# Encoder block in two parts: bf16 copies of three weights stored to DRAM by the first part and read by the second

## The edit

Three DRAM scratch tensors hold bf16 copies. In part 0 SyncE stores them from SBUF: `w_in` in one DMA at slot 12 of the attention stage, one `w_up` tile (1 MB) and one pair of `w_down` tiles (0.5 MB) in each of row tiles 2 to 12 of the feed-forward. In part 1 GpSimd loads the copies, with no change of type, in rows of 1024 elements (2 KB) for `w_up` and `w_down` and of 2048 elements (4 KB) for `w_in`; before, the rows of `w_up` had 256 elements. Part 1 has one DMA where it had two for each `w_up` tile and each pair of `w_down` tiles, and one where it had eight for `w_in`. The places of the loads in GpSimd's program stay as they are. `w_ada`, `w_out`, `w_pool` and all loads of part 0 are untouched.

```diff
--- before.py
+++ after.py
@@ -408,6 +408,9 @@
     i2_d = din("i2", [2, 2])
 
     gate_d = [nc.dram_tensor("gate%d" % i, [2, D], F32, kind="Internal").ap() for i in range(2)]
+    win_s = nc.dram_tensor("win_s", [8, 128, 2048], BF16, kind="Internal").ap()
+    wup_s = nc.dram_tensor("wup_s", [11, 4, 128, 1024], BF16, kind="Internal").ap()
+    wdn_s = nc.dram_tensor("wdn_s", [11, 2, 128, 1024], BF16, kind="Internal").ap()
     x1_d = [nc.dram_tensor("x1_%d" % i, [2048, D], F32, kind="Internal").ap() for i in range(2)]
 
     wada_v = wada_d.rearrange("(kc p) e -> p kc e", p=128)
@@ -500,6 +503,8 @@
         h2T = abf(64, [8, 2050])
         wup2 = [abf(o, [8, 512]) for o in (32, 40, 48, 56, 8, 16, 24, 142.25, 192.75, 0, 166.75)]
         wdn_u = [abf(97 + 2 * j, [1024]) for j in range(NJ)]
+        wup4 = [w.rearrange("p (g k) e -> p g (k e)", k=2) for w in wup2]
+        wdn2 = [abf(97 + 4 * m, [2, 1024]) for m in range(11)]
         G = abf(150.75, [GSLOTS, 256])
         cg = [af32(162.75 + i, [256]) for i in range(3)]
         cv = [af32(174.75 + i, [256]) for i in range(3)]
@@ -586,6 +591,9 @@
 
         l_wup = [sem("l_wup%d" % m) for m in range(11)]
         l_wdn = [sem("l_wdn%d" % j) for j in range(NJ)]
+        st_win = sem("st_win")
+        st_wup = sem("st_wup")
+        st_wdn = sem("st_wdn")
         a_sq2 = sem("a_sq2")
         a_ln2 = sem("a_ln2")
         a_rstd2 = sem("a_rstd2")
@@ -794,7 +802,7 @@
                 last_t = -1
                 for t in range(len(GROUPS[part][0])):
                     transposes(t)
-                pe.wait_ge(l_win, 128 * (part + 1))
+                pe.wait_ge(l_win, 128 + 16 * part)
                 last = Slot()
                 for si, sl in enumerate(slots):
                     tail = si - base[-1]
@@ -891,7 +899,7 @@
                         grp, j = i // NJ, i % NJ
                         st_ = i % 3
                         if grp == 0:
-                            pe.wait_ge(l_wup[j // 2], 32 * (part + 1))
+                            pe.wait_ge(l_wup[j // 2], 32 + 16 * part)
                         if i >= 3:
                             pe.wait_ge(d_tap, 2 * (f0 + i - 2))
                         for which in range(2):
@@ -907,8 +915,10 @@
                         if tt == 0:
                             pe.wait_ge(g_G, f0 + NJ * grp + 2 * qq + 2)
                         for j in (2 * qq, 2 * qq + 1):
-                            if ev == 0:
-                                pe.wait_ge(l_wdn[j], 16 * (part + 1))
+                            if ev == 0 and part == 0:
+                                pe.wait_ge(l_wdn[j], 16)
+                            elif ev == 0 and j % 2 == 0:
+                                pe.wait_ge(l_wdn[j], 32)
                             for h2 in range(2):
                                 if j == 0 and ev > 0:
                                     pe.wait_ge(d_dn, e0 + 2 * ev - 1 + h2)
@@ -1360,6 +1370,13 @@
             load_win()
             pool.wait_ge(stage, 4)
 
+            def reload_win():
+                pool.wait_ge(st_win, 16)
+                pool.dma_start(out=win, in_=win_s.rearrange("k p e -> p k e")).then_inc(l_win, 16)
+
+            def reload_up(m):
+                pool.dma_start(out=wup4[m], in_=wup_s[m].rearrange("g p e -> p g e")).then_inc(l_wup[m], 16)
+
             def load_up(m):
                 pool.dma_start(out=wup2[m][:, :, 0:256],
                                in_=wup_v[:, :, m * 256:(m + 1) * 256]).then_inc(l_wup[m], 16)
@@ -1403,8 +1420,13 @@
                     pool.dma_start(out=wout[:, kc, :], in_=wout_v[:, kc, :]).then_inc(l_wout, 16)
                 pool.wait_ge(p_qk, q0 + len(QK[part]))
                 pool.wait_ge(p_uv, u0 + len(UV[part]))
+                if part == 0:
+                    pool.wait_ge(st_win, 16)
+                else:
+                    pool.wait_ge(st_wup, 176)
+                    pool.wait_ge(st_wdn, 176)
                 for m in range(4):
-                    load_up(m)
+                    (load_up, reload_up)[part](m)
                 pool.wait_ge(stage, 4 * (2 + 3 * part))
 
                 o0 = before(NS, part)
@@ -1415,7 +1437,7 @@
                     pool.tensor_tensor(out=x1[n % 5][0:M, :], in0=x1[n % 5][0:M, :], in1=otmp[n % 2][0:M, :],
                                        op=ALU.add).then_inc(g_x1, 1)
                     if n in (2, 4, 6, 8, 10):
-                        load_up(3 + n // 2)
+                        (load_up, reload_up)[part](3 + n // 2)
                 pool.wait_ge(stage, 4 * (3 + 3 * part))
 
                 def load_down(j):
@@ -1426,7 +1448,8 @@
                 for k in range(FUNITS + DN_LAG):
                     if part == 0 and k == FUNITS - 12:
                         pool.wait_ge(p_up, f0 + FUNITS - NJ + 8)
-                        load_win()
+                        pool.wait_ge(st_wup, 176)
+                        reload_win()
                     if k < FUNITS:
                         st_ = k % 3
                         pool.wait_ge(a_silu, f0 + k + 1)
@@ -1437,7 +1460,10 @@
                         pool.tensor_tensor(out=G[:, k % GSLOTS, :], in0=cv[st_], in1=sg[st_],
                                            op=ALU.mult).then_inc(g_G, 1)
                     if k < 2:
-                        load_up(9 + k)
+                        (load_up, reload_up)[part](9 + k)
+                    elif k < 13 and part == 1:
+                        pool.dma_start(out=wdn2[k - 2],
+                                       in_=wdn_s[k - 2].rearrange("g p e -> p g e")).then_inc(l_wdn[2 * k - 4], 16)
                     elif k < 13:
                         load_down(2 * k - 4)
                         load_down(2 * k - 3)
@@ -1495,7 +1521,10 @@
                     if t + 3 < NT[part]:
                         sp.wait_ge(g_xn, n0 + t + 1)
                         load_xt(part, t + 3)
-                for sl in slots:
+                for si, sl in enumerate(slots):
+                    if part == 0 and si == 12:
+                        sp.wait_ge(l_win, 128)
+                        sp.dma_start(out=win_s.rearrange("k p e -> p k e"), in_=win).then_inc(st_win, 16)
                     if sl.norm is not None and sl.norm + 3 < NT[part]:
                         sp.wait_ge(g_xn, n0 + sl.norm + 1)
                         load_xt(part, sl.norm + 3)
@@ -1543,7 +1572,16 @@
                 for ev in range(2):
                     sp.dma_start(out=x1r[ev], in_=x1_d[part][ev * 128:(ev + 1) * 128, :]).then_inc(l_x1r[ev], 16)
                 for ev in range(16):
+                    if part == 0 and 2 <= ev < 13:
+                        m = ev - 2
+                        sp.wait_ge(l_wup[m], 32)
+                        sp.dma_start(out=wup_s[m].rearrange("g p e -> p g e"), in_=wup4[m]).then_inc(st_wup, 16)
+                        sp.wait_ge(l_wdn[2 * m], 16)
+                        sp.wait_ge(l_wdn[2 * m + 1], 16)
+                        sp.dma_start(out=wdn_s[m].rearrange("g p e -> p g e"), in_=wdn2[m]).then_inc(st_wdn, 16)
                     if ev == 15 and part == 0:
+                        sp.wait_ge(st_wup, 176)
+                        sp.wait_ge(st_wdn, 176)
                         sp.wait_ge(p_up, FUNITS - NJ + 14)
                         for t in range(3):
                             load_xt(1, t)
```

## The program it belongs to

```python
def encoder_layer(x, c, ...):
    sh1, sc1, g1, sh2, sc2, g2 = split(silu(c) @ w_ada + b_ada)          # D = 1024
    h = rmsnorm(x, norm1_g) * (1 + sc1) + sh1
    q, k, v, u = split(h @ w_in)                                         # w_in 1024 x 2048
    a = neighborhood_attention(rmsnorm(q), rmsnorm(k), v, rpb)
    p = multiscale_pool(u, w_pool, pool_scale)
    x = x + g1 * (concat(a, p) @ w_out)                                  # w_out 1024 x 1024
    h = rmsnorm(x, norm2_g) * (1 + sc2) + sh2
    gate, val = split(dwconv3(h @ w_up, conv_w, conv_b))                 # w_up 1024 x 5632
    return x + g2 * ((silu(gate) * val) @ w_down)                        # w_down 2816 x 1024
```

## Baseline

| quantity | value |
|---|---|
| time, median of 3 runs | 1925.49 us |
| span of the profiled execution, slowest core (core 3) | 1909.8 us |
| spans of the eight cores | 1892.7 to 1909.8 us |
| PE / DVE / ACT / POOL busy | 85% / 62% / 51% / 34% |
| part 1, output projection | about 1323 to 1420 us |
| part 1, feed-forward | about 1420 to 1905 us |
| software queue over the whole run | 64672 packets, 60.04 MB, 23.1% of 16 engines |
| `ys` store in 1500 to 1840 us, issue to landing | 2.6 us, median of 12 |
| PE waiting for `w_down` in 1418 to 1470 us | 3.1 us in 4 waits |

### Profiler output for the unedited kernel

How to read it: one execution, slowest core, us unless ns; L and a number is a source line. 1 busy time by engine, 2 the same in 40 slices (tenths; PEclk the granted TensorE clock), 3 DMA queues, 4 the chain that set the end, 5 groups by cost and what they waited for, 6 DMA issues and landing times.

```text
span 1909.8 us, 37795 instructions; the slowest of 8 cores (1892.7 to 1909.8 us)
## 1 busy us (share of the span) xinstructions
PE 1628.7 (85%) x11452; PEld 1052.9 (55%) x11452; DVE 1178.6 (62%) x2548; ACT 975.0 (51%) x2058; POOL 645.6 (34%) x678
## 2 busy tenths in 40 slices
PE   3429988878599999999975898887859999999998
PEld 1115555434467777777743455543436777777774
DVE  0015786745467777777743578774547777777774
ACT  0016777655444444444424578764645444444442
POOL 3244210216353333333335321020635333333333
PEclk9759999969799999999996899995979999999999
DMA  9982222499991011011164223349999101101011
GB/s 125 156 205 78 100 91 94 122 214 252 223 157 46 30 39 45 23 45 42 33 160 152 67 99 110 98 117 213 241 222 166 45 24 46 45 24 45 34 35 45
DMA packets 100189, 196.16 MB, mean 103 GB/s; under 512 B 8838, under 2 KB 54022, under 8 KB 99736
## 3 DMA queue, kind: packets, MB, share of 16 engines
q0 software_dynamic: 64672, 60.04, 23.1%
q1 hardware_dynamic: 35320, 133.71, 20.9%
HBM read 220.18 MB, written 33.57 MB: 133 GB/s over the span
## 4 chain that ended last, share of the span: by engine, by line
PE 60%; DMA 15%; DVE 9%; issue 7%; ACT 6%; POOL 3%; SPq 1%; DVEq 0%; ACTq 0%; POOLq 0%
PE ps L899 27%; PE ps L915 14%; DMA x<-s_arena 7%; PE ps L689 4%; PE ps L673 4%; DMA s_arena<-w_ada 2%; DMA s_arena<-w_down 2%; DVE s_arena L1341 2%; PE ps L760 2%; ACT s_arena L985 2%; DVE ps L1208 2%; PE ps L744 1%; PE ps L632 1%; DVE s_arena L1321 1%; DVE s_arena L1145 1%
## 5 line engine op out<-in xcount | busy, mean ns | idle before, releaser
L899 PE MATMUL ps<-s_arena 128*128 128x258 bf16 x5632 | 681.5, 274 | 8.6 <-SPq L617 4.0
L899 PEld LDWEIGHTS ps<-s_arena 128*128 128x128 bf16 x5632 | 548.9, 98 | 156.9 <-issue 14.5
L1437 POOL TENSOR_TENSOR s_arena<-s_arena 128x256 bf16<-128x256 f32 x352 | 256.9, 730 | 599.1 <-ACT s_arena L1101 569.3
L1321 DVE SCALAR_TENSOR_TENSOR s_arena<-ps,s_convw,s_arena 128x256 f32<-128x256 f32 x704 | 336.9, 479 | 189.2 <-ACT s_arena L1089 186.4
L1089 ACT ACTIVATE s_arena<-ps,s_convb,s_convw 128x256 f32<-128x256 f32 x352 | 198.6, 564 | 472.7 <-PE ps L899 472.5
L1324 DVE SCALAR_TENSOR_TENSOR s_arena<-ps,s_convw,s_arena 128x256 f32<-128x256 f32 x704 | 340.4, 483 | 75.6 <-DVE s_arena L1321 2.8
L915 PE MATMUL ps<-s_arena 128*128 128x512 bf16 x1408 | 367.9, 382 | 19.8 <-DVE s_arena L1341 8.5
L915 PEld LDWEIGHTS ps<-s_arena 128*128 128x128 bf16 x1408 | 134.2, 98 | 136.3 <-issue 47.4
L1093 ACT ACTIVATE s_arena<-ps,s_convb,s_convw 128x256 f32<-128x256 f32 x352 | 196.0, 557 | 4.6 <-POOL s_arena L1437 4.4
L1376 POOL TENSOR_SCALAR s_arena<-s_arena,s_stat 128x1024 bf16<-128x1024 f32 x37 | 105.1, 2842 | 212.7 <-ACT s_stat L950 212.7
L985 ACT ACTIVATE s_arena<-ps 128x360 bf16<-128x360 f32 (+3 forms) x256 | 132.2, 527 | 83.0 <-DVE ps L1208 44.8
(11 more groups left out here) (91 smaller groups left out, 1575.3 us busy)
## 6 DMA issues: line engine op xcount, KB each, us to landing
s_arena<-rpbT SPq DMA_DIRECT2D x64, 640.0 KB, 4.6
s_arena<-w_up POOLq DMA_DIRECT2D x44, 512.0 KB, 43.2
s_arena<-xs SPq DMA_DIRECT2D x37, 512.0 KB, 4.2
s_arena<-xp SPq DMA_DIRECT2D x32, 512.0 KB, 8.2
x<-s_arena SPq DMA_DIRECT2D x32, 512.0 KB, 10.5
s_arena<-x SPq DMA_DIRECT2D x32, 512.0 KB, 3.3
s_arena<-w_ada POOLq DMA_DIRECT2D x48, 256.0 KB, 12.2
s_arena<-w_down POOLq DMA_DIRECT2D x44, 256.0 KB, 22.9
```

Source lines behind the costliest of these rows:

```text
L899: ins = pe.matmul(bank(2 * st_ + which)[:, 0:258], lhsT=wup2[j // 2][:, kc, which * 256 + j % 2 * 128: which * 256 + j % 2 * 128 + 128], r ...
L1321: dve.scalar_tensor_tensor(out=buf, in0=bank(2 * st_ + w)[:, 0:256], scalar=cw[:, ch, 0:1], in1=buf, op0=ALU.mult, op1=ALU.add).then_inc(d ...
L1437: pool.tensor_tensor(out=G[:, k % GSLOTS, :], in0=cv[st_], in1=sg[st_], op=ALU.mult).then_inc(g_G, 1)
```

## A guess before measuring

It took DMA engines filled by small software packets, delaying SyncE's chained stores, to bound the second part's output projection. Gains of 13 + 3 + 1 us less 1 us for stores gave 16 us less: 1909.5 us, range 1899 to 1921.

## On the chip

Faster: a run takes 0.89% less time than it did.

The changed kernel takes 1906.12 us (median of 10 runs) where the kernel before took 1923.22 us in the same sitting (10 runs). The ratio is 0.9911, with a 95% interval of 0.9888 to 0.9935: 17 us less, with 12 to 22 us inside the interval. The medians are over all ten runs, the ratio leaves disturbed ones out, and the span of a single profiled execution can lie some us off either.

What follows compares the result with a forecast made beforehand.

Steps and rivals of the forecast that it cites:

- The place: Second part's output projection, 1323 to 1420 us, and the first down matmuls after it: where the change was to act.
- the output projection's term: Second part's output projection: fewer software packets make stores land sooner, so the stage takes 84 us instead of 97, 13 less.
- The start, 97 us: Length of the second part's output projection before the change, read as 1323 to 1420 us.
- The end, 84 us: Same stage after, set by TensorE: 70 us for 17 tiles at 4.1 us, plus 14 us for last norm and barrier.
- fewer packets: Output projection: software packets fall to about a quarter, at 100 ns per 2 KB, their engine share from 62% to some 22%.
- The 181 ns given for a 4 KB packet of the other queue: Output projection: engine time of one hardware-queue packet, used beside the estimate of 100 ns for a 2 KB software packet.
- the sum: Whole kernel: 13 + 3 + 1 - 1 = 16 us less, giving 1909.5 us.
- What w_down and the clock were to give: Feed-forward start, second part: w_down's 21.24 us load no longer holds the first down matmuls, 3 us; less clock sag, about 1 us.
- The granted clock: Behind the second part's output projection: a clock that sags less (0.68 at the stage's end) gives about 1 us.
- The stores: Part 0: 20 MB of added stores, free in the feed-forward; w_in's in the attention stage cost 1 us.
- The opposite case: Part 0's attention starved 10 us or more by the 4 MB store, SyncE's stores still binding: about 1932 us; slower: 0.05.
- the two main terms: Second part: 13 us from the output projection, and 3 us from w_down plus about 1 us from the clock.

## Looking back

### Why the prediction was right, and where its reasons were not

**Cause of the outcome.** The kernel is 17 us faster (ratio 0.9911, 0.9888 to 0.9935) because the second part reads w_up from a bf16 copy instead of the float32 weight. With w_up alone through the copy the ratio was 0.9910 (0.9892 to 0.9928); the copies of w_down and w_in add nothing that can be measured. The loads share the DMA engines with the stores and loads of SyncE in the output projection, and the float32 ones hold these up so that TensorE waits: a store of 512 KB lands after 10.6 us before and 7.3 us after. In profiles, part 1 takes 879.4 us from its first input projection before the change, 882.9 us with all stores and no use of the copies, 865.7 us changed, and 864.7 us with w_up's copy alone.

**The place was right.** The prediction put the gain into the second part's output projection and the first units of its feed-forward, and it lies there: 93.7 to 86.0 us and 55.7 to 50.5 us on the mean of the cores, and 0.4 us in the 22 units behind those and nothing in the next 131. It was also right that the stores of the output projection carried its chain, though there were six of them (61.2 us) and not seven.

**The size of the output projection's term was too large.** It said 13 us; 7.7 us came. It had two parts. The start, 97 us, was read from the core that ended last, whose stage was 4 us longer than the mean of the cores; on that core alone it went from 97.8 to 85.9 us. The end, 84 us, assumed that the stage would then be TensorE's, with 4.1 us a tile, and that x1 stores would land in 4 to 5 us. They land in 7.3 us, and three of them and an input load of 9.23 us still carry the chain. TensorE's pace alone was met when the bf16 loads were taken out of the stage as well: 3.9 us a tile with TensorE busy 59.73 of 60 us, stores in 2.9 us, stage 79.0 us. That leaves 13 us outside the tiles (79.0 - 17 x 3.9), near the 14 us assumed. So the change removes about half of what the software traffic costs: of the 14.7 us from 93.7 to 79.0 it gets 7.7.

**The reason given, fewer packets, was wrong.** The prediction held that small packets fill the engines, that their number would fall to a quarter, and that a packet of the new loads costs 100 ns. In fact the number fell to a tenth (13540 to 1360) and one costs 222 ns (0.219 x 86 x 16 / 1360), so that the share came out at the forecast 22% by two errors that cancel. When w_up was loaded from its bf16 copy with a change of type on the way, the DMA made 10400 packets of 504 B in 70 us, even more than the 8958 before the change, and the stage took 83.7 us, with all of the gain. When it was loaded from a float32 copy with long rows, the DMA made 708 packets in 70 us and the stage took 102.3 us, the whole kernel 1.0041 times the time before (1.0024 to 1.0058). The number of packets does not decide; the gain comes with the bf16 copy, in 1360 packets as in 10400. What it is about the copy, the bytes read, the kind of conversion or its layout, these runs do not tell. The 181 ns given for a 4 KB packet of the other queue is 175 ns by the rows it was taken from (0.504 x 97 x 16 / 4464), which changes nothing in the sum.

**What w_down and the clock were to give was 4 us, and 5.6 us came, by another way.** The prediction counted w_down's own load of 21.24 us as what is cured. TensorE's waits for w_down, 4.5 us on the mean of the cores, are indeed gone, but it is w_up's copy that cures them: with w_down still loaded as float32 the first 22 units took 50.4 us, as in the changed kernel, and TensorE waited for no w_down load. These loads stand behind w_up's last tiles in the same software queue. The granted clock played no part that can be told: at the feed-forward's start it was 0.89 after the change, in the 20 us from 1404, and 0.91 before, in the 25 us from 1420.

**The stores were hidden.** They were priced at 1 us. With the stores alone the ratio was 0.9992 (0.9979 to 1.0005), and the attention stage of the first part, into which the 4 MB of w_in fall, took 273.3 us against 273.8. The opposite case, in which the 4 MB store starves the attention by 10 us, did not occur: the store landed in 16 us, and the input loads beside it are issued three tiles ahead.

**That the sum came so close is partly luck.** The errors of the two main terms have opposite signs, 13 for 7.7 and 4 for 5.6, but they do not cancel: in the profiles the measured terms make 13.3 us, not 16. The timed difference is 17 us. Part of the gap is the profile of the kernel before, which caught a short execution: its slowest core took 1909.8 us, where the shortest of the ten timed runs was 1918.81 us. With the profile of the kernel that only adds the stores as the base (882.9 us) part 1 is 17.2 us shorter. A profile of one execution places a gain well and sizes it to some 3 us here.

**What stays open.** Why loads from the float32 weight hold the stores of the output projection up so much more isn't settled. The sum of both queues' shares doesn't order the kernels: 112% before (93.7 us), 102% with bf16 and a change of type (83.7 us), 86% changed (86.0 us), 89% with float32 and long rows (102.3 us). Nor does a simple limit on DRAM traffic stand out: counting float32 reads at twice the bytes landed, core 3 moved (12.34 + 2 x 4.52) / 70 = 305 GB/s before and (14.68 + 5.24) / 70 = 285 GB/s after, but (10.00 + 2 x 5.14) / 70 = 290 GB/s in the slowest kernel, with the float32 copy. The Trainium skill, "DMA: Bandwidth & Descriptors", section "Specifications", gives about 358 GB/s of DRAM bandwidth for a core; the mean of 10 us or more stays below it in every stretch read here (347 GB/s at most, at the changed kernel's start of the feed-forward), while single slices of 2 us pass it (429 GB/s).

### What to carry to other kernels

A weight that is loaded twice in float32 and used in bf16 is worth storing as bf16 by its first user, if there is a quiet stretch for the store and a crowded one at the second load; here only the one of three weights whose second load falls into the crowded stretch paid. Do not price such a load by the number of its packets: 10400 packets from a bf16 copy left a stage of 83.7 us, 708 from a float32 copy one of 102.3 us. Look at what shares the engines with it, and at what queues behind it: the lateness of w_down was w_up's. Before a stage is called an engine's, check that the DMA latency left after the change is off its chain; here moving the remaining loads out was worth nearly as much again inside the stage (7.0 us), though 2.8 us of it came back at the next.

### What the runs showed of the hardware that was not expected

- A software-queue DMA that changes no type joins short rows: 512 B rows went in packets of 3.6 KB on the mean (1440 for 5.24 MB). The same rows with a change of type, bf16 to fp16, went in 10400 packets of 504 B on the mean.
- A DMA with a change of type from long float32 rows makes packets that land 7.3 KB and hold an engine for 0.75 us each, on the mean. Four of the other queue's 16 stores of 512 KB then took 17.9 to 22.5 us, though the median of the stage was 6.6 us; beside the 512 B packets of the kernel before the median was 10.6 us, and 2.9 us with no software traffic.
- A packet that lands 504 B with a change of type took 73 ns of an engine from the float32 weight (to bf16) and 44 ns from a bf16 copy (to fp16), each as the mean over 70 us of a crowded stage.
